# Giving the first four units of an RWKV-7 stage a prelude of their own

## The chip, the cores and the metric

The program runs on all eight cores of one Trainium2 chip. Every core does the whole layer for one prompt sequence of 2048 tokens and for four of the 32 sample tokens; the cores don't talk to each other. The time is the device time of the slowest core in microseconds (us).

## What is computed

One trunk layer: an RMS norm, three groups of dilated window attention, RWKV-7 time mixing on the same normalised input, sigmoid gates that merge the two, an output projection, and a SwiGLU FFN. The change touches only the time mixing of the prompt. Cut to what matters:

```python
xm = pf + (shifted - pf) * lw['mu_shift']          # pf: projected columns, shifted: those of the token before
r, k, v, xw, xa, xg = split_cols(xm, [B_WIDTH] * 3 + [DECAY_LORA, AAA_LORA, GATE_LORA])
log_w = -jax.nn.softplus(-(lw['w0'] + jnp.tanh(xw) @ lw['w2'])) - 0.5
decay = jnp.exp(-jnp.exp(log_w))
a = jax.nn.sigmoid(lw['a0'] + xa @ lw['a2'])
gate = jax.nn.sigmoid(xg) @ lw['g2']
kk = heads(k * lw['k_k'])
kk = kk / jnp.maximum(jnp.sqrt(jnp.sum(kk * kk, axis=-1, keepdims=True)), 1e-12)
k = k * (1.0 + (a - 1.0) * lw['k_a'])
def step(S, inp):                                  # over the tokens, one 64 x 64 state per head
    sa = jnp.einsum('bhij,bhj->bhi', S, -kk_t)
    S = S * w_t[:, :, None, :] + sa[..., None] * (kk_t * a_t)[:, :, None, :] + v_t[..., None] * k_t[:, :, None, :]
    return S, jnp.einsum('bhij,bhj->bhi', S, r_t)
```

## The kernel before, in words

Four phases run one after the other, with a barrier of all engines between them: A (norm and transposes), B (attention), D (RWKV) and E (merge, output projection, FFN). The change is in phase D, whose code is five functions, one for each engine's queue: `D_tensor` (PE), `D_scalar` (ACT), `D_vector` (DVE), `D_pool` (POOL) and `D_sync` (SP, DMA issues). Every queue runs in order. The semaphore waits are written by hand: each operation adds one to its engine's counter under a key (`DV.by("mk", e)`), and whoever needs it waits for that value (`DV.to("mk", e)`).

**Units and blocks.** D makes its rows in 32 units `e`: a unit is 512 tokens (a chunk) by 128 channels (two heads). Four units in a row (`e % 4`) are the four channel groups of one chunk; units 0 to 15 are one half of the heads, 16 to 31 the other. A unit makes the rows that the recurrence needs (`AR`, `Bf`, `Kf`, `Vf`, `rk`). The recurrence then goes in blocks `p` of 128 tokens by the four channel groups, so block 0 can begin only when units 0 to 3 are all done (`lower`, `gram_b` and `gram_k` wait for unit `p + 3`).

**One unit**, in the order of its data: PE projects r, k and v (`proj_r`, `proj_k`, `proj_v`: eight matmuls of 128 x 512 each, all of them on line 1265, the helper `mm`). ACT scales each product out of PSUM into `tmr`, `tmk`, `tmv` (`scaled`, L1761), and DVE adds the share of the token before (`mix`, L1987) into `rr`, `kq`, `Vf`. PE makes the decay and the rate from the low-rank rows `lw` (`decay`, `rate`), ACT takes the tanh of both into `dec` and `al` (L1838, L1847), DVE sums the decay over the tokens in four scans (`decay_sums`, L2041) and scales the keys into `kf` (`key_scale`, L2051). ACT squares the keys into `kk2` (L1821), PE sums them (`norm_sum`), DVE inverts the sum (`norm_floor` L2100, `norm_inverse` L2106), ACT spreads it over the columns of `kk2` (`inverse_spread`, L1828), PE turns that into PSUM (`norm_rows`, L1396), and DVE multiplies it in (`a_rows`, L1978). Between these ACT makes `gam`, `gC` and the inverse (L1858, L1868, L1875), DVE makes `gamma_keys` (L2092), `rate_keys` (L2069), `bonus_rows` (L2061) and `b_rows` (L2081), and POOL three products, `key_rows` (L1087), `r_rows` (L1098) and `k_rows` (L1109), besides the one-column copies that carry the last token over to the next chunk (`save_*`, `restore_*`, L1013 to L1080).

**Low-rank rows.** In three of each four units a low product is made as well: `low_proj(e, 0)` gives `lw` (decay and rate, needed at once), `low_proj(e, 1)` and `low_proj(e, 2)` give `xg` and `xh` for the gate, needed many steps later.

**The loop of steps.** Every queue is a loop over `t` from -8 in which the operations of several units and blocks are interleaved by hand: PE's body begins with `proj_k(t - 1)`, has `proj_v(t - 1)`, `decay(t - 1)`, `rate(t - 1)`, `norm_sum(t - 1)` and `norm_rows(t - 1)` between the steps of block `t - 5` (inverse by repeated squaring) and block `t - 6` (state and output), and ends with `low_proj(t, 1)`, `low_proj(t, 0)`, `proj_r(t)` and `lower(t - 4)`. An operation whose unit or block lies outside 0 to 31 issues nothing. So the steps up to 4 hold nothing but the rows of units 0 to 3.

**PSUM and buffers.** There are eight PSUM banks `pb[0]` to `pb[7]`. The recurrence holds banks 2 to 7; all projections, decay, rate and the turned norm share banks 0 (`E0`: r, v, rate, low 2) and 1 (`E1`: k, decay, turned norm, low 0 and 1). The rows `rr, kq, kk, kk2, dec, al, kf, gam` exist once, so unit `e` waits for the last reader of unit `e - 1` (as `decay_tanh(e)` does for `Bf` and `KT` of `e - 1`). `proj_k(e)` waits for `A` of unit `e - 1`, the last operation on bank 1.

**Loads.** `D_sync` loads the chunks of the normed input into `hc[0]` and `hc[1]`; at `t = 4` it reloads `hc[0]` with chunk 2 once unit 3 has been projected. The weights `Ws` are in place before D.

Of the kernel before, what the change touches and what calls it, by code (L numbers as in the profile page):

```python
# [81 lines left out]
def build(tables):  # L82
# [55 lines left out]
    with ExitStack() as st:  # L138
# [868 lines left out]
        def D_pool(p):  # L1007
# [35 lines left out]
            def save_r(e):  # L1043
# [15 lines left out]
            def save_k(e):  # L1059
# [15 lines left out]
            def save_v(e):  # L1075
# [3 lines left out]
                p.wait_ge(*DG.to("rsv", e))  # L1079
                p.tensor_copy(out=carry[:, 8 + e % 4:9 + e % 4], in_=tmv[:, 512:513]).then_inc(*DG.by("svv", e))  # L1080

            def key_rows(e):
# [4 lines left out]
                p.tensor_tensor(out=kf[:], in0=kq[:], in1=kf[:], op=ALU.mult).then_inc(*DG.by("k2", e))  # L1087

            def r_rows(e):
# [8 lines left out]
                p.tensor_tensor(out=AR[cg % 3][:, a_, 1, :].rearrange(b4, b=4), in0=rr[:].rearrange(b4, b=4), in1=gam[:, :, 1:129], op=ALU.mult).then_inc(*DG.by("R", e))  # L1098

            def k_rows(e):  # L1100
# [8 lines left out]
                p.tensor_tensor(out=Kf[cg % 2][:, a_, :], in0=kf[:], in1=dec[:], op=ALU.mult).then_inc(*DG.by("KT", e))  # L1109
# [61 lines left out]
            for t in range(-8, NU + 16):  # L1171
                merge_weights(t - NU - 2)
                r_rows(t - 2)
                save_low(t - 1, 1)
                restore_low(t, 2)
                kept_state(t - 7)
                save_r(t - 1)
                k_rows(t - 2)
                restore_v(t - 1)
                save_v(t - 2)  # L1180
                first_W(t - 5)
                save_low(t - 1, 2)
# [5 lines left out]
                key_rows(t - 1)  # L1188
                save_k(t - 1)
# [8 lines left out]
        def D_sync(s):  # L1198
# [64 lines left out]
        def D_tensor(pe):  # L1263
# [18 lines left out]
            def low_proj(e, k):  # L1282
# [3 lines left out]
                if k == 0:  # L1286
                    if low(e, 1):
                        pe.wait_ge(*DV.to("ml", e))
                    if e >= 1:
                        pe.wait_ge(*DV.to("A", e - 1))  # L1290
                    pass
                if k == 1:
                    if e >= 1:
                        pe.wait_ge(*DV.to("A", e - 1))
                    pass
                if k == 2:
                    if e >= 5:
                        pe.wait_ge(*DA.to("VtE", e - 5))
                    elif e >= 1:
                        pe.wait_ge(*DA.to("alT", e - 1))  # L1300
                    pass
                proj(e, 12 + k, E0 if k == 2 else E1, "Pl", e)

            def proj_r(e):
# [3 lines left out]
                if low(e, 2):  # L1308
                    pe.wait_ge(*DV.to("ml", e))
                if e >= 5:  # L1310
                    pe.wait_ge(*DA.to("VtE", e - 5))
                elif e >= 1:
                    pe.wait_ge(*DA.to("alT", e - 1))
                proj(e, e % 4, E0, "Pr", e)

            def proj_k(e):
# [3 lines left out]
                if low(e, 0):  # L1320
                    pe.wait_ge(*DV.to("ml", e))
                if low(e, 1):
                    pe.wait_ge(*DV.to("ml", e))
                if e >= 1:
                    pe.wait_ge(*DV.to("A", e - 1))
                proj(e, 4 + e % 4, E1, "Pk", e)

            def proj_v(e):
# [3 lines left out]
                pe.wait_ge(*DV.to("mr", e))  # L1332
                proj(e, 8 + e % 4, E0, "Pv", e)
# [26 lines left out]
            def decay(e):  # L1360
# [342 lines left out]
            for t in range(-8, NU + 7):  # L1703
                proj_k(t - 1)
# [5 lines left out]
                proj_v(t - 1)  # L1710
# [23 lines left out]
                norm_sum(t - 1)  # L1734
# [3 lines left out]
                norm_rows(t - 1)  # L1738
# [17 lines left out]
        def D_scalar(a):  # L1756
# [6 lines left out]
            def low_scaled(e, k):  # L1763
# [5 lines left out]
                scaled(e, 12 + k, E0 if k == 2 else E1, tml, ("Pl", "tl"))  # L1769
# [8 lines left out]
            def scaled_r(e):  # L1778
# [5 lines left out]
                scaled(e, e % 4, E0, tmr, ("Pr", "tr"))  # L1784

            def scaled_k(e):
# [5 lines left out]
                scaled(e, 4 + e % 4, E1, tmk, ("Pk", "tk"))  # L1792

            def scaled_v(e):
# [5 lines left out]
                scaled(e, 8 + e % 4, E0, tmv, ("Pv", "tv"))  # L1800
# [13 lines left out]
            def key_square(e):  # L1814
# [1227 lines left out]
```

## Time and profile before

| | us |
|---|---|
| median of the 3 runs shown (2313.4 to 2487.71) | 2321.18 |
| device time of the profiled execution | 2319.11 |
| its span on the slowest core (core 4), first to last instruction | 2317.6 |
| spans of the eight cores in it | 2290.9 to 2317.6 |
| phase D on core 4: first matmul to first matmul of E | 646.1 to 1533.3 |

All times in the rows are us from the start of the span of core 4. The profiled execution's own time is 1.5 us above its span and 2.1 us under the median.

### The profile page before, as it was taken

The page shows a single profiled execution, that of the slowest core. Times are in us where ns is not written, and L with a number is a line of the kernel's source. Part 1 is how long each engine was busy: PE and PEld are TensorE (multiplying, and loading weights), DVE is VectorE, ACT ScalarE, POOL GpSimd, SP SyncE. Part 2 cuts the span into 40 slices and gives each one's busy share as a digit, 9 for nine tenths or more (in the row PEclk, how much of TensorE's full clock was granted, in tenths as well). Part 3 has the DMA queues.
Part 4 walks back from the last instruction along what each step waited for, and adds up shares of the span by engine and source line. Part 5 has one row for each costly group of instructions (what it writes and reads, how often), then busy time and mean ns, then how long its engine had stood idle before and what let it go on. Part 6 is the DMA issues. An engine that isn't in the chain of part 4 may idle for free.

```text
span 2317.6 us, 63757 instructions; the slowest of 8 cores (2290.9 to 2317.6 us)
## 1 busy us (share of the span) xinstructions
PE 2032.0 (88%) x22795; PEld 1159.7 (50%) x22795; DVE 1267.8 (55%) x2111; ACT 1001.2 (43%) x2275; POOL 622.2 (27%) x804
## 2 busy tenths in 40 slices
PE   2788999877557899999999997789999999999998
PEld 1455444333224666566666665545444455555443
DVE  3565665787545777768878785443343422222222
ACT  5466676555324665556666664311222311111111
POOL 0344233343312434443434433210001011111000
PEclk9999999988777998989999997789999999999999
DMA  9822613531120001340110005560433265553132
GB/s 234 196 104 102 125 48 71 131 105 46 46 65 24 21 16 31 39 59 20 44 33 14 20 8 96 93 132 15 128 100 83 92 101 58 58 61 44 67 115 82
DMA packets 152175, 169.64 MB, mean 73 GB/s; under 512 B 74524, under 2 KB 120220, under 8 KB 151232
## 3 DMA queue, kind: packets, MB, share of 16 engines
q1 hardware_dynamic: 66848, 122.27, 17.0%
q0 software_dynamic: 85024, 43.29, 15.6%
q8 instruction: 194, 3.18, 0.6%
q14 instruction: 109, 0.89, 0.1%
HBM read 157.95 MB, written 50.88 MB: 90 GB/s over the span
## 4 chain that ended last, share of the span: by engine, by line
PE 70%; DVE 10%; issue 7%; DMA 4%; ACT 4%; POOL 3%; DVEq 0%; SPq 0%; ACTq 0%; POOLq 0%
PE ps L1265 26%; PE ps L2772 13%; PE ps L2650 8%; PE ps L2815 7%; PE ps L477 6%; DVE t_nr L751 3%; PE ps L2635 2%; POOL t_kb L708 2%; DMA t_Axst<-x 2%; ACT t_Pq L640 1%; PE ps L1396 1%; PE ps L507 1%; DVE t_t2k L737 1%; PE ps L2419 1%; DMA num_scr<-t_nr 1%
## 5 line engine op out<-in xcount | busy, mean ns | idle before, releaser
L1265 PE MATMUL ps<-t_hc,t_Wr 128*128 128x512 bf16 (+1 forms) x864 | 215.0, 396 | 20.3 <-DMA t_bo<-bo 16.3
L477 PE MATMUL ps<-t_W,t_hT 128*128 128x512 bf16 x768 | 193.3, 402 | 6.0 <-ACT t_Vr L676 2.1
L2874 DVE TENSOR_TENSOR t_actT<-t_sgl,ps 128x410 bf16<-128x410 f32 (+1 forms) x110 | 64.0, 582 | 233.3 <-PE ps L2772 233.3
L640 ACT ACTIVATE t_Pq<-ps,t_nm 128x256 bf16<-128x256 f32 (+1 forms) x384 | 158.8, 441 | 46.9 <-DVE t_mx L759 23.3
L2772 PE MATMUL ps<-t_hF,t_WG 128*128 128x410 bf16 (+1 forms) x880 | 170.9, 336 | 1.1 <-DMA t_WG<-w_gate 1.0
L2772 PE MATMUL ps<-t_hF,t_WU 128*128 128x410 bf16 (+1 forms) x880 | 170.9, 336 | 0.0
L2815 PE MATMUL ps<-t_Wd,t_actT 128*128 128x512 bf16 (+1 forms) x748 | 161.8, 379 | 0.0
L2824 ACT ACTIVATE t_sgl<-ps 128x410 f32<-128x410 f32 (+1 forms) x110 | 56.5, 514 | 239.4 <-PE ps L2772 239.4
L649 ACT COPY t_Pk<-ps 128x1024 bf16<-128x1024 bf16 (+1 forms) x96 | 82.4, 859 | 145.7 <-PE ps L527 145.7
L1265 PEld LDWEIGHTS ps<-t_hc,t_Wr 128*128 128x128 bf16 (+1 forms) x864 | 79.8, 101 | 118.3 <-issue 41.3
L1978 DVE TENSOR_TENSOR t_NW<-ps,t_NW 128x512 bf16<-128x512 f32 x128 | 88.3, 690 | 89.4 <-ACT t_NW L1913 64.7
L1265 PE MATMUL ps<-t_NW,t_Lt 64*64 64x128 bf16 (+1 forms) x2560 | 108.8, 230 | 28.9 <-issue 7.8
L477 PEld LDWEIGHTS ps<-t_W,t_hT 128*128 128x128 bf16 x768 | 91.7, 126 | 78.4 <-issue 27.4
L2650 PE MATMUL ps<-t_hc,t_Wg 128*128 128x512 bf16 x512 | 123.5, 397 | 3.4 <-SPq L162 3.4
L2772 PEld LDWEIGHTS ps<-t_hF,t_WG 128*128 128x128 bf16 x880 | 85.0, 97 | 68.3 <-issue 1.4
L2772 PEld LDWEIGHTS ps<-t_hF,t_WU 128*128 128x128 bf16 x880 | 85.2, 97 | 68.0 <-issue 0.3
L2815 PEld LDWEIGHTS ps<-t_Wd,t_actT 128*128 128x128 bf16 (+1 forms) x748 | 72.4, 97 | 89.1 <-issue 0.9
L1265 PEld LDWEIGHTS ps<-t_NW,t_Lt 64*64 64x64 bf16 x2560 | 85.3, 117 | 51.8 <-issue 48.7
L706 POOL TENSOR_TENSOR t_qb<-t_t1q,t_t2q 128x512 bf16<-128x512 f32 x48 | 64.5, 1343 | 166.1 <-DVE t_t2q L737 166.1
L1920 ACT CAST t_Lt<-ps 128x512 bf16<-128x512 f32 x160 | 94.6, 591 | 26.3 <-PE ps L1265 26.3
L1913 ACT CAST t_NW<-ps 128x512 bf16<-128x512 f32 x128 | 74.9, 585 | 68.8 <-PE ps L1265 68.2
L708 POOL TENSOR_TENSOR t_kb<-t_t1k,t_t2k 128x512 bf16<-128x512 f32 x48 | 60.8, 1267 | 161.2 <-DVE t_dm L768 73.2
(377 smaller groups left out, 4333.3 us busy)
## 6 DMA issues: line engine op xcount, KB each, us to landing
t_hc<-hT_scr SPq DMA_DIRECT2D x12, 1024.0 KB, 8.9
kv_p<-t_kv SPq DMA_DIRECT2D x21, 512.0 KB, 2.7
num_scr<-t_nr SPq DMA_DIRECT2D x32, 264.0 KB, 3.0
t_nr<-num_scr SPq DMA_DIRECT2D x16, 528.0 KB, 3.8
t_Axst<-x SPq DMA_DIRECT2D x16, 512.0 KB, 12.6
t_Rx<-x SPq DMA_DIRECT2D x16, 512.0 KB, 5.0
x_scr<-t_Rx SPq DMA_DIRECT2D x16, 512.0 KB, 3.3
t_Yx<-x_scr SPq DMA_DIRECT2D x16, 512.0 KB, 4.4
```

The lines of the kernel that those rows point to most:

```text
L477: ins = pe.matmul(pb[M1_ if j == 1 else M0_], lhsT=hT[:, kc, tok0:tok0 + d * 127 + 1:d], rhs=W3[k % 2][j][:, kc, :], start=(kc == 0), stop ...
L640: ins = a.activation(out=Pq[u][:, hh, c0:256], in_=pb[4 + 2 * u + hh % 2][:, hh // 2 * 256 + c0:hh // 2 * 256 + 256], func=AF.Exp, scale=0 ...
L649: a.copy(out=Pk[u][:, :, k0:2, :], in_=pbh[T0_].rearrange("p (h k q) -> p h k q", h=4, k=2)[:, :, k0:2, :]).then_inc(*BA.by("PT", b, u))
L708: p.tensor_tensor(out=kb[t % 2][:], in0=t1k[:], in1=t2k[:], op=ALU.add).then_inc(*BG.by("kb", t))
L751: v.tensor_reduce(out=row[:, 0, 520 + 4 * u:524 + 4 * u].rearrange("p (j e) -> p e j", e=2), in_=sc[:, :, :, c0:256], axis=AX.X, op=ALU.ma ...
L1265: return pe.matmul(out, lhsT=lhsT, rhs=rhs, start=start, stop=stop, skip_group_check=True)
L1913: a.copy(out=NW[:, :, 0, :], in_=S01[:, :, 0, :]).then_inc(*DA.by("N", p, k))
L1920: a.copy(out=Lt[:].rearrange("p g t -> p (g t)"), in_=S2[:, :]).then_inc(*DA.by("L", p, k))
L1978: return v.tensor_tensor(out=out, in0=in0, in1=in1, op=op)
L2650: ins = pe.matmul(pb[j], lhsT=W[:, kc, c0:c0 + 128], rhs=src[:, kc, :], start=(kc == 0), stop=(kc == nk - 1), skip_group_check=True)
L2772: ins = pe.matmul(pb[2 * (k % 2) + j][:, 0:n_], lhsT=W[f % 2][:, kc, :], rhs=hF[:, kc, hc0:hc0 + n_], start=(kc == 0), stop=(kc == 7), ski ...
L2815: ins = pe.matmul(pb[4 + 2 * (q % 2) + hf][0:nrow(i), :], lhsT=actT[:, f, i * 128:i * 128 + nrow(i)], rhs=Wd[:, f, hf * 512:(hf + 1) * 512 ...
```

## The change

Units 0 to 3 (`FIRST = 4`) leave the loops. Every engine gets a prelude in front of its loop, and the loops start at `t = 4` and pass -1 (nothing) for a unit below 4 (`rest`). In the prelude each product has a PSUM bank of its own (r 0, k 1, v 2, decay 3, rate 4, turned norm 5, low 7, with the norm sums in bank 6 as before), and the eight row buffers exist twice, the second set in buffers that block 0 and unit 8 need only later (`yt[0..6]` and `AR[2]`). So a unit of the prelude waits for the last readers of unit `e - 2`. `low_proj(1, 1)` and `low_proj(2, 2)` move behind the four units. The reload of `hc[0]` at `t = 4` also waits for `low_proj(2, 2)`. In the prelude only unit 0's `restore_*` are done, as the column they set stays zero for the first chunk. One memset is added (`gam_b`), and ten one-column memsets of POOL (L1015) are no longer issued; apart from that the instructions are the same ones in another order.

```diff
+        FIRST = 4
+        gam_b = AR[2][:].rearrange("p a s t -> p (a s t)").bitcast(F32)[:, 0:516].rearrange("p (b t) -> p b t", b=4)
+        pairs = {"rr": (rr[:], yt[0][:]), "kq": (kq[:], yt[1][:]), "kk": (kk[:], yt[2][:]), "kk2": (kk2[:], yt[3][:]),
+                 "dec": (dec[:], yt[4][:]), "al": (al[:], yt[5][:]), "kf": (kf[:], yt[6][:]), "gam": (gam[:], gam_b)}
+        def row(name, e):
+            return pairs[name][e % 2 if e < FIRST else 0]
+        def before(e):
+            return e - 2 if e < FIRST else e - 1
+        def bank(name, e):
+            if e < FIRST:
+                return {"r": 0, "k": 1, "v": 2, "dec": 3, "al": 4, "D2": 5, "low": 7}[name]
+            return {"r": E0, "k": E1, "v": E0, "dec": E1, "al": E0, "D2": E1, "low": E0 if e % 4 == 2 else E1}[name]
+        def restored(e):
+            return 0 if e < FIRST else e
+        def rest(e):
+            return e if e >= FIRST else -1
...
# POOL
-            for t in range(-8, NU + 16):
+            restore_low(0, 0)
+            restore_k(0)
+            restore_r(0)
+            restore_v(0)
+            save_low(0, 0)
+            for e in range(FIRST):
+                save_k(e)
+                save_r(e)
+                save_v(e)
+                key_rows(e)
+                r_rows(e)
+                k_rows(e)
+            save_low(1, 1)
+            save_low(2, 2)
+            for t in range(FIRST, NU + 16):
...
# SP
                     for k_ in ("Pr", "Pk", "Pv"):
                         s.wait_ge(*DP.to(k_, t - 1))
+                    if t == FIRST:
+                        s.wait_ge(*DP.to("Pl", 2))
...
# PE
             def proj_r(e):
...
-                if low(e, 2):
+                if e > FIRST and low(e, 2):
                     pe.wait_ge(*DV.to("ml", e))
-                if e >= 5:
+                if e > FIRST:
                     pe.wait_ge(*DA.to("VtE", e - 5))
                 elif e >= 1:
-                    pe.wait_ge(*DA.to("alT", e - 1))
-                proj(e, e % 4, E0, "Pr", e)
+                    pe.wait_ge(*DV.to("mr", e - 1))
+                proj(e, e % 4, bank("r", e), "Pr", e)
             def proj_k(e):
...
+                if e >= FIRST:
+                    if low(e, 0) or low(e, 1):
+                        pe.wait_ge(*DV.to("ml", e))
                     pe.wait_ge(*DV.to("A", e - 1))
-                proj(e, 4 + e % 4, E1, "Pk", e)
+                elif e >= 1:
+                    pe.wait_ge(*DV.to("mk", e - 1))
+                proj(e, 4 + e % 4, bank("k", e), "Pk", e)
...
             def norm_rows(e):
...
-                else:
-                    pe.wait_ge(*DA.to("decT", e))
+                elif e >= 1:
+                    pe.wait_ge(*DV.to("A", e - 1))
...
-            for t in range(-8, NU + 7):
-                proj_k(t - 1)
+            low_proj(0, 0)
+            for e in range(FIRST):
+                proj_k(e)
+                if e:
+                    decay(e)
+                    rate(e)
+                proj_r(e)
+                if e == 0:
+                    decay(e)
+                    rate(e)
+                if e:
+                    norm_rows(e - 1)
+                proj_v(e)
+                norm_sum(e)
+            low_proj(1, 1)
+            low_proj(2, 2)
+            norm_rows(FIRST - 1)
+            for t in range(FIRST, NU + 7):
+                proj_k(rest(t - 1))
...
# ACT
-            for t in range(-8, NU + 16):
+            low_scaled(0, 0)
+            scaled_k(0)
+            low_tanh(0, 0)
+            for e in range(FIRST):
+                if e:
+                    scaled_k(e)
+                    decay_tanh(e)
+                    rate_tanh(e)
+                scaled_r(e)
+                key_square(e)
+                if e == 0:
+                    decay_tanh(e)
+                    rate_tanh(e)
+                scaled_v(e)
+                gamma(e)
+                gamma_end(e)
+                gamma_inv(e)
+                inverse_spread(e)
+            low_scaled(1, 1)
+            low_scaled(2, 2)
+            for t in range(FIRST, NU + 16):
...
# DVE
-            for t in range(-8, NU + 7):
+            low_mix(0, 0)
+            for e in range(FIRST):
+                mix_k(e)
+                mix_r(e)
+                decay_sums(e)
+                key_scale(e)
+                if e:
+                    a_rows(e - 1)
+                    b_rows(e - 1)
+                mix_v(e)
+                norm_floor(e)
+                norm_inverse(e)
+                rate_keys(e)
+                gamma_keys(e)
+                bonus_rows(e)
+            low_mix(1, 1)
+            low_mix(2, 2)
+            a_rows(FIRST - 1)
+            b_rows(FIRST - 1)
+            for t in range(FIRST, NU + 7):
```

In every function of a unit, `if e:` with a wait for `e - 1` becomes `if before(e) >= 0:` with a wait for `before(e)`, and a row buffer or bank is named by `row` and `bank`; the waits that `proj_v`, `decay`, `rate` and `low_proj` have in the prelude are for the last reader of their own bank (`mv`, `decT`, `alT` of unit `e - 1`, and `ml` of the low product before).

## Rows read from the trace of the kernel before

**Rows 1.** Windows view, core 4: busy us and count per engine, granted clock, DMA, rate

```profile
core 4: us, PE busy (x) PEld busy (x) DVE busy (x) ACT busy (x) POOL busy (x), PEclk, DMA share, GB/s
646.05:723.04 76.99, 49.06 (x184) 22.59 (x185) 37.70 (x67) 26.16 (x44) 16.14 (x39) 0.74 0.12 35
723.04:1540.00 816.96, 735.25 (x14544) 488.57 (x14544) 593.49 (x994) 457.25 (x875) 312.14 (x453) 0.89 0.20 39
```

**Rows 2.** The same view: first matmuls of D, the ones after, and unit 3

```profile
646.05:649.50 3.45, 3.41 (x9) 1.21 (x10) 0.47 (x6) 0.00 (x0) 0.00 (x0) 0.50 1.04 305
649.50:655.30 5.80, 5.55 (x25) 2.11 (x23) 2.25 (x3) 2.63 (x5) 0.56 (x5) 0.99 0.36 98
704.10:723.04 18.94, 11.33 (x41) 5.57 (x40) 9.62 (x17) 5.90 (x10) 3.55 (x9) 0.68 0.19 56
```

**Rows 3.** Chain of waits through unit 3: start us, us, what

```profile
704.28 3.43 PE ps L1265 x8
707.80 0.70 ACT t_tmr L1761
...
711.54 0.70 ACT t_tmv L1761
712.40 0.76 DVE t_Vf L1987
...
713.30 1.23 PE ps L1265 x4
714.67 0.70 ACT t_al L1847
...
720.97 1.10 PE ps L1396 x4
722.23 0.70 DVE t_AR L1978
722.93 0.14 issue
723.06 11.42 PE ps L1265 x96
```

**Rows 4.** Groups of 646 to 723 us: busy us, mean ns of one, idle before

```profile
L2041 DVE TENSOR_TENSOR_SCAN t_dec<-t_cst,t_dec 128x128 f32<-128x128 f32 x16 | 9.7, 663 | 0.0
L1265 PE MATMUL ps<-t_bo,t_kk 128*128 128x2 f32 x32 | 5.5, 292 | 0.0
...
L1087 POOL TENSOR_TENSOR t_kf<-t_kq,t_kf 128x512 f32<-128x512 f32 x4 | 5.1, 1270 | 18.7 <-DVE t_kf L2051 18.7
...
L2092 DVE SCALAR_TENSOR_TENSOR t_kk<-t_kq,t_nkk,t_gam 128x512 f32<-128x512 f32 x4 | 4.6, 1143 | 2.4 <-ACT t_gC L1868 2.4
...
L1987 DVE SCALAR_TENSOR_TENSOR t_rr<-ps,t_omm_c,t_tmr 128x512 f32<-128x512 f32 x4 | 3.0, 752 | 4.7 <-ACT t_tmr L1761 4.7
...
L2069 DVE SCALAR_TENSOR_TENSOR t_al<-t_al,t_kq 128x512 f32<-128x512 f32 x4 | 2.7, 684 | 0.0
...
L1828 ACT COPY t_kk<-t_dinv 128x512 f32<-128x512 f32 x4 | 2.4, 605 | 0.0
...
L2051 DVE TENSOR_SCALAR t_kf<-t_al,t_cols,t_c2ka 128x512 f32<-128x512 f32 x4 | 2.2, 546 | 9.5 <-ACT t_al L1847 9.5
```

**Rows 5.** Scans and `gamma_keys` in the whole trace: ns min/median/max

```profile
L2041 DVE TENSOR_TENSOR_SCAN t_dec<-t_cst,t_dec x128: 390/398/1448, 659.8 to 1397.2; 128x128 f32<-128x128 f32 x128
...
L2092 DVE SCALAR_TENSOR_TENSOR t_kk<-t_kq,t_nkk,t_gam x32: 730/751/1773, 663.1 to 1400.6; 128x512 f32<-128x512 f32 x32
```

**Rows 6.** Timeline: start us, us, engine, line, what, count

```profile
731.84 1.90 PE L1265 MATMUL ps<-t_hc,t_Wr 128*128 128x512 bf16 x8
...
739.83 1.51 DVE L2041 TENSOR_TENSOR_SCAN t_dec<-t_cst,t_dec 128x128 f32<-128x128 f32 x4
```

**Rows 7.** The matmuls of `lower` on cores 5 and 6: first to last start

```profile
L1265 PE MATMUL ps<-t_Bf,t_AR x512: 186/193/238, 724.6 to 1480.6; 64*64 64x64 bf16 x171
...
L1265 PE MATMUL ps<-t_Bf,t_AR x512: 186/193/259, 721.3 to 1459.1; 64*64 64x64 bf16 x171
```

More of the change, by code:

```diff
@@ L1187, in D_pool @@
                 restore_k(t)
-                key_rows(t - 1)
-                save_k(t - 1)
+                key_rows(rest(t - 1))
+                save_k(rest(t - 1))
                 restore_low(t, 1)
@@ L1709, in D_tensor @@
                 turn_state(t - 7)
[L1710 removed]
+                proj_v(rest(t - 1))
                 state(t - 6, 0)
@@ L1717, in D_tensor @@
                     late_gate(LAST)
-                last_tokens(t - 1)
+                last_tokens(rest(t - 1))
                 gram_k(t - 5)
-                decay(t - 1)
-                rate(t - 1)
+                decay(rest(t - 1))
+                rate(rest(t - 1))
                 step_L(t - 5, 2)
@@ L1844, in rate_tanh @@
                 a.wait_ge(*DP.to("al", e))
-                if e:
-                    a.wait_ge(*DV.to("Bf", e - 1))
-                a.activation(out=al[:], in_=pb[E0][:, :], func=AF.Tanh, scale=0.5, bias=ha0[:, 4 * hh + a_:4 * hh + a_ + 1]).then_inc(*DA.by("alT", e))
+                if before(e) >= 0:
+                    a.wait_ge(*DV.to("Bf", before(e)))
+                a.activation(out=row("al", e), in_=pb[bank("al", e)][:, :], func=AF.Tanh, scale=0.5, bias=ha0[:, 4 * hh + a_:4 * hh + a_ + 1]).then_inc(*DA.by("alT", e))
             def gamma(e):
@@ L1998, in low_mix @@
                     v.wait_ge(d_xgo, 32)
-                mix(e, 12 + k, E0 if k == 2 else E1, low_dst(e, k), tml, ("tl", "rsl", "ml"))
+                mix(e, 12 + k, bank("low", e), low_dst(e, k), tml, ("tl", "rsl", "ml"))
             def low_half(e, k):
@@ L2010, in mix_r @@
                     return
-                if e:
-                    v.wait_ge(*DG.to("R", e - 1))
-                    v.wait_ge(*DV.to("rk", e - 1))
-                mix(e, e % 4, E0, rr[:], tmr, ("tr", "rsr", "mr"))
+                if before(e) >= 0:
+                    v.wait_ge(*DG.to("R", before(e)))
+                    v.wait_ge(*DV.to("rk", before(e)))
+                mix(e, e % 4, bank("r", e), row("rr", e), tmr, ("tr", "rsr", "mr"))
             def mix_k(e):
@@ L2018, in mix_k @@
                     return
[L2019 to L2024 removed]
+                if before(e) >= 0:
+                    v.wait_ge(*DA.to("kk2", before(e)))
+                    v.wait_ge(*DG.to("k2", before(e)))
+                    v.wait_ge(*DV.to("B0", before(e)))
+                    v.wait_ge(*DV.to("A0", before(e)))
+                mix(e, 4 + e % 4, bank("k", e), row("kq", e), tmk, ("tk", "rsk", "mk"))
             def mix_v(e):
@@ L2279, in D_vector @@
             v.memset(cst[:, 3:4], 1.0).then_inc(*DV.by("ones"))
+            v.memset(gam_b, 1.0).then_inc(*DV.by("gam1b"))
             v.memset(gam[:], 1.0).then_inc(*DV.by("gam1"))
```

185 lines of the change are left out of this document (87 added, 98 removed).

## The prediction

> **What bounds the kernel now.** I first looked at where phase D stands and what its stretches look like. The windows view shows two different stages [rows 1]: from the first matmul at 646.05 to 723.04 us, where units 0 to 3 are made, PE is busy 49.1 of 77.0 us (64%), DVE 37.7, ACT 26.2, POOL 16.1, at a granted clock of 0.74; from there to the end of D PE is busy 735 of 817 us (90%) at 0.89. So the loop proper is bound by PE, and the change doesn't touch its content. The first 77 us are bound by nothing: no engine is full. The chain of waits says why [rows 3]. In unit 3 it goes PE (k, 3.43 us), ACT, DVE, ACT, DVE, PE (decay and rate, 1.23), ACT, and after the scans the turned norm (PE, 1.10) and DVE's `t_AR`; only then the next PE piece starts, at 723.06. Two engines or three stand still at each link, as bank 1 is held until `A` of the unit before. The window of unit 3 is 18.94 us long with 11.3 us of PE and 9.6 of DVE in it [rows 2]. The step before 723.06 is also what releases the rest: from there the chain is one PE piece of 11.42 us, so that D's later steps follow PE [rows 3]. Any us taken off the 77 moves the whole rest of D, and E behind its barrier, by as much.
>
> **What the change does, part by part.**
>
> *Prices.* Eight projection matmuls take 3.43 us when the clock is down [rows 3] and 1.90 when it is up [rows 6]. Decay and rate take 1.23 and the turned norm 1.10 us of PE [rows 3], the norm sum 5.5 / 4 = 1.4 [rows 4]. On DVE a mix is 0.75, `key_scale` 0.55, rows like `rate_keys` 0.68, and four scans 1.51 where POOL is idle [rows 4, 6].
>
> *DVE in one unit.* Three mixes 2.25, scans 1.5, `key_scale` 0.5, five row operations (`A0`, `B0`, `rk`, `A`, `Bf`) at 0.6 to 0.66 from start to start 3.2, the two small ones 0.4: 7.9 us. To this comes what POOL costs it. A scan has a median of 398 ns in the whole trace but a mean of 663 in this stretch, and `gamma_keys` 751 against 1143 [rows 4, 5]; both run there beside a POOL product of 1.27 us. That is 4 x 0.27 + 0.39 = 1.5 us per unit already now, and I keep this figure: 9.4 us. A check from the other side: DVE's 37.7 us less 0.8 of constants and 2.2 of low mixes, plus the `rk` and `Bf` of unit 3 that fall after the window, is 36.2, or 9.0 per unit [rows 1, 4].
>
> *PE in one unit.* Clock up: 3 x 1.90 + 1.23 + 1.4 + 1.1 = 9.4 us, or 8.0 if the pieces join without their tails. Clock down: 3 x 3.43 + 3.7 = 14.0 us.
>
> *Which waits are left.* With a bank per product `proj_k(e)` waits for `mk` of unit e - 1 and no longer for `A`. ACT's queue still holds `scaled_k(e + 1)` behind `inverse_spread(e)`, which waits for DVE's inverse. From that inverse the ring is: spread 0.61, four ACT operations of about 0.6 (k, two tanh, r), the mix 0.75, scans 1.5, `key_scale` 0.5, `A` and `Bf` 1.3 with some of POOL's share, the v mix 0.75, and 0.4 for the two small ones: 9.0 to 9.5 us with four hand-overs of 0.15 to 0.2. While it runs DVE does `rate_keys`, `gamma_keys` and `bonus_rows` of unit e. So DVE, PE at the upper clock and this ring want 9.4, 8.0 to 9.4 and 9.0 to 9.5; three things so close collide at times, and I take 9.6 us per unit.
>
> *The sum.* Unit 0 can't be overlapped: low product 3.45 at the lower clock [rows 2], k and r 1.9 to 2.0 each, decay and rate 1.23 (at 654.8), tanh, scans, `key_scale`, v mix, inverse, three row operations with POOL's 1.5: DVE is done with it at about 662.0. The clock was up in just this place before, 0.99 from 649.5 to 655.3 [rows 2]. Units 1 to 3: 3 x 9.6 = 28.8, to 690.8. Then what has been moved behind: `low_mix(1, 1)` 0.75, `low_proj(2, 2)` 2.0 (it waits for that mix; `low_proj(1, 1)` is long done), ACT's scaling 0.7, `low_mix(2, 2)` 0.75, `A` of unit 3 0.7, hand-overs 1.0; the turned norm lies beside them. Without this tail `A` would come some 2 to 3 us sooner. Here 5.9, so `low_proj(4, 0)` starts at 696.7 + 0.3 = 697.0 instead of 723.06: **26 us less**.
>
> *Costed at nothing.* The memset of `gam_b` (of the size of a row operation at most) lies in the wait for the constants, which ends when PE's does, as the first matmul comes at 646. The ten POOL memsets that go are off the chain. POOL's order: `save_k(e + 1)` is now behind `k_rows(e)`, which waits for the inverse decay; POOL's unit is 3 x 1.27 + 0.6 = 4.4 us of 9.6, so `scaled_k` of the next unit finds `svk` done; if not, the ring gets longer by up to 1.3 us a unit (4 us in all, in the range). SP: the reload of `hc[0]` waits for `low_proj(2, 2)`, which is still sooner than unit 3 is projected today, and the chunk is wanted four steps later. `proj_r(4)` waits for `mr` of unit 3, done long before. The loop's first matmuls ran partly at the lower clock, and will after the tail too: a gain of 0 to 2.5 us, taken as 0.
>
> *To the time.* 2321.2 (median; the profiled execution is at 2319.1, 2.1 below it) less 26 is **2295 us**, 1.1%. The instructions and so the cost of the later stages are the same.
>
> *Beside a page.* The stretched scans and `gamma_keys` [rows 4, 5] stand beside a rule of the Trainium skill, "SBUF — State Buffer", section "Who interferes with whom": a DVE instruction with two SBUF inputs contends with a GpSimd instruction that reads SBUF. By that rule more overlap between the two engines speaks against this change, as the third rival does; the trace agrees in kind.
>
> **Rivals.**
>
> 1. *More than that.* POOL's products fall beside mixes and `A`, which read PSUM, and PE's pieces join: 660.2 for unit 0, 3 x 8.5, tail 6.0: 691.7, 31 us less, **2290** or a little under. For it: in the loop the scans do run at 398 ns [rows 5]. Against: `b_rows` follows `key_scale` at a distance of 0.6 us, just when POOL starts on `kf`.
> 2. *PE at the lower clock.* If its short gaps keep the clock down, PE is the bound: 646.1 + 3.45 + 4 x 14.0 less one turned norm, 704.5, then low 1 and low 2 at 3.43 each and 2.7 to `A`: 714, 9 us less, **2312**. For it: the stretch ran at 0.74 [rows 1]. Against: gaps of 5 us went before the low rows, and PE would be busy 8 to 9 of 9.6 us, as in the loop at 0.89 [rows 1].
> 3. *POOL's whole products on DVE.* All of 3 x 1.27 us per unit lengthens DVE: 11.7 per unit, 664 + 35 + 6: 705, 18 us less, **2303**. Today only 1.5 of 3.8 are paid.
> 4. *The loop gives it back* (the other side). PE reaches the loop in another rhythm and the granted clock of 723 to 1540 falls. Two cores with the same instructions need 756.0 and 737.8 us from the first to the last `lower` [rows 7], so the rhythm is worth up to 18 us. The gain is gone where PE's 735 us grow by 26, at a clock of 0.89 x 735 / 761 = 0.86. At 0.84 they grow by 44: 2321 - 26 + 44 = **2339**. Against it: the slowest core is already one with a long loop.
> 5. *It doesn't do what it says*: one queue's order keeps the units in a row, 17 to 19 us each; within 5 us of **2321**.
>
> **How the numbers follow.** My forecast (20 to 31 us less, 2290 to 2301) gets 0.60, rival 1 (below 2290) 0.10, rival 2 0.10, rival 3 0.10, rival 4 0.06, rival 5 0.04. The range is 2281 to 2313: it holds the forecast, rivals 2 and 3 and most of rival 1, whose lower part takes in some 8 us of the rhythm of rival 4 in the good direction. A change of over 2% (46 us) is about what a measurement of this kernel can tell from none; no case sums to that, as even a prelude that costs 31 us (two thirds of PE's lower-clock work left out) would be needed. So faster 0.04, same 0.93, slower 0.03.
>
> **What would show it.** Right: the stretch from the first matmul of D to `low_proj(4, 0)` is 48 to 54 us instead of 77; units 1 to 3 are 9 to 10.5 us apart at the `t_kq` mixes; DVE is busy over 85% of the time between; the granted clock of the stretch is above 0.85; the loop is as long as before within 5 us. Wrong: a granted clock near 0.6 and PE with no gaps (rival 2); scans of 0.6 us and more throughout (rival 3); a loop 20 us longer (rival 4); PE waiting on a tanh or on `t_AR` in each unit (rival 5). The prediction falls if the fill is over 65 us long, or the rest of the span grows.

## The result and the profile after

The changed kernel took 2298.51 us (median of 6 runs, 2289.09 to 2486.2) against 2321.85 for the kernel before (6 runs, 2313.4 to 2487.71): ratio 0.9888, 95% interval 0.9848 to 0.9927. Three executions (2487.71 before; 2438.58 and 2486.2 changed, in which one half of the chip ran at a lower clock) are slow ones, which pull the medians up and which the ratio leaves out. The medians are 23 us apart, and the changed one is 3.5 us above the predicted 2295; by the ratio the change is worth 26 us (17 to 35 by its interval), where 26 were forecast. Both are inside the 2% that count as the same. The profiled execution after took 2296.74 us, its slowest core is core 1 (span 2295.2 us).

Windows view of the changed kernel, core 1, from D's first matmul to the start of `low_proj(4, 0)`: start to the first `t_kq` mix, the three distances from one such mix to the next, unit 3 up to the end of its `bonus_rows`, and the tail. It answers to [rows 1, 2]. "Beat" below is the distance between the `t_kq` mixes of two units behind unit 0's, where nothing of the start is in it any more.

```profile
core 1: us, PE busy (x) PEld busy (x) DVE busy (x) ACT busy (x) POOL busy (x), PEclk, DMA share, GB/s
649.01:700.51 51.50, 42.11 (x185) 18.97 (x185) 39.10 (x70) 25.93 (x44) 21.13 (x29) 0.86 0.13 35
649.01:655.85 6.84, 6.84 (x22) 2.60 (x23) 1.25 (x9) 1.55 (x3) 0.18 (x1) 0.66 0.68 188
655.85:665.73 9.88, 9.88 (x51) 4.68 (x50) 8.39 (x14) 8.00 (x14) 5.57 (x7) 1.00 0.08 28
665.73:674.92 9.19, 8.76 (x46) 4.25 (x45) 9.04 (x16) 5.65 (x10) 4.95 (x7) 1.00 0.00 1
674.92:684.12 9.20, 7.78 (x33) 3.37 (x31) 9.05 (x17) 5.29 (x10) 4.81 (x6) 0.81 0.00 1
684.12:693.63 9.51, 4.69 (x28) 2.60 (x26) 9.15 (x17) 4.76 (x8) 4.72 (x6) 0.87 0.01 3
693.63:700.51 6.88, 4.16 (x13) 1.46 (x13) 2.21 (x5) 0.68 (x1) 0.90 (x3) 0.68 0.14 32
```

The 77.0 us of the kernel before are 51.5 here (50.9 on core 4, from 641.07 to 691.98, and in the mean of the eight cores, where the kernel before has 77.2). DVE is busy 9.04 of 9.19 us in a middle beat: the row-making has found an engine that is full, where before none was. PE's busy time falls from row to row (9.9, 8.8, 7.8, 4.7 us), and the granted clock, 1.00 in the first two of these, is below that later (0.81, 0.87, and 0.68 in the tail). Unit 3's 9.5 us hold a wait of 0.22 us for ACT. The sum of the parts is 16.7 + 9.2 + 9.2 + 9.5 + 6.9 = 51.5.

Groups of the changed kernel, core 1, 649 to 700 us, shapes apart. They answer to [rows 4]; `L2116` are the scans, `L2144` `rate_keys`, `L2156` `b_rows`, `L2136` `bonus_rows`.

```profile
L2144 DVE SCALAR_TENSOR_TENSOR t_yt<-t_yt 128x512 f32<-128x512 f32 x2 | 3.5, 1727 | 0.1
L1120 POOL TENSOR_TENSOR t_AR<-t_yt,t_AR 128x512 bf16<-128x512 f32 x2 | 3.3, 1626 | 0.0
...
L2156 DVE SCALAR_TENSOR_TENSOR t_Bf<-t_al,t_cols,t_dec 128x512 bf16<-128x512 f32 x2 | 3.0, 1509 | 0.0
...
L2116 DVE TENSOR_TENSOR_SCAN t_dec<-t_cst,t_dec 128x128 f32<-128x128 f32 x8 | 2.7, 401 | 0.4 <-ACT t_dec L1893 0.4
...
L2136 DVE SCALAR_TENSOR_TENSOR t_rk<-t_yt,t_hrk 128x512 bf16<-128x512 f32 x2 | 1.5, 740 | 0.0
```

POOL's share of DVE has moved. Each operation has one row for the even and one for the odd units; those shown are of units 1 and 3, and for the scans and `b_rows` of units 0 and 2. The scans, 663 ns each before, run at 401; `rate_keys`, 684 before, takes 1727, and `b_rows` 1509 against 740 for `bonus_rows`, an operation of the same form. In unit 2 `rate_keys` is as long (1.73 us); in unit 0 `gamma_keys` (1.67 us) and `bonus_rows` (1.75) are the stretched ones.

The chain of waits of the changed kernel, core 1, through the tail (start us, us, what):

```profile
693.70 0.67 DVE t_xg L2062
694.38 0.14 issue
694.51 3.59 PE ps L1303 x8
698.18 0.69 ACT t_tml L1816
...
699.03 0.06 DVE t_xh L2062
...
699.70 0.68 DVE t_AR L2053
700.37 0.14 issue
700.51 5.51 PE ps L1303 x21
```

`low_proj(2, 2)` starts only when the mix of low product 1 is done, as both use bank 7, 5.7 us after PE's last matmul (3.9 to 4.4 on six of the cores), and takes 3.59 us, the price of the lower clock [rows 3]: 0.51 was granted over it. Only after its scaling and mix comes `t_AR`, the `A` of unit 3.

**Where the time went.** First starts of groups on each core give four stages; means of eight cores in each kernel's profiled execution. "Fill" here ends at the first matmul of `lower`, "rows" at the last write of `Bf` (unit 31), "rest of D" at E's first matmul.

| us | start of D | fill | rows | rest of D | E | mean span |
|---|---|---|---|---|---|---|
| before | 644.0 | 83.2 | 669.5 | 126.9 | 783.0 | 2306.6 |
| changed | 644.7 | 55.4 | 668.0 | 133.0 | 782.6 | 2283.7 |
| changed, profiled again (e10) | 644.6 | 55.5 | 666.0 | 130.5 | 784.5 | 2281.2 |
| old banks and order in a prelude (e4) | 644.2 | 83.7 | 672.0 | 131.0 | 784.0 | 2314.9 |

The fill is 27.8 us shorter. The loop, as long as it makes rows, is not longer (1.5 and 3.5 us less, one core differs from another by up to 15). But 4 to 6 us are given back in the last 130 us of D, and e4, which saves nothing in the fill, is 4 us longer there as well.

Much of this is the same matmuls at a lower clock. The windows view of "rest of D", core 4, of the kernel before and then of the changed one:

```profile
core 4: us, PE busy (x) PEld busy (x) DVE busy (x) ACT busy (x) POOL busy (x), PEclk, DMA share, GB/s
1405.83:1533.26 127.43, 90.23 (x1813) 63.45 (x1814) 63.55 (x98) 38.47 (x75) 32.01 (x36) 0.73 0.54 100
...
1367.38:1501.31 133.93, 98.08 (x1813) 68.12 (x1814) 63.59 (x98) 38.35 (x75) 32.01 (x36) 0.67 0.50 95
```

In the mean of the eight cores PE is busy 92.6 us there before, at a granted clock of 0.72, and idle for 34.4; in the changed kernel it is busy 96.6 at 0.68 and idle 36.4, and when profiled again busy 94.4 at 0.71 and idle 36.2. So of the 6.1 us of the first profile 4.0 are matmuls that take longer at the lower clock, of the 3.6 of the second 1.8.

### The profile page after: what moved, and what is told of

The parts are those of the page before. It is cut to its first block, busy times and chain, and to the rows that moved or that the text cites. A ratio compares the mean times of both kernels' runs of the same rounds, so it can differ in the third digit from the quotient of the medians.

```text
span 2295.2 us, 63713 instructions; the slowest of 8 cores (2270.5 to 2295.2 us)
## 1 busy us (share of the span) xinstructions
PE 2026.3 (88%) x22795; PEld 1153.8 (50%) x22795; DVE 1267.6 (55%) x2112; ACT 999.7 (44%) x2275; POOL 625.6 (27%) x793
## 3 DMA queue, kind: packets, MB, share of 16 engines
q1 hardware_dynamic: 66848, 122.27, 16.7%
## 4 chain that ended last, share of the span: by engine, by line
PE 71%; DVE 10%; issue 8%; ACT 4%; DMA 4%; POOL 3%; DVEq 0%; SPq 0%; ACTq 0%; POOLq 0%
PE ps L1303 27%; PE ps L2867 13%; PE ps L2745 8%; PE ps L2910 7%; PE ps L477 6%; DVE t_nr L751 3%; PE ps L2730 2%; POOL t_kb L708 2%; DMA t_Axst<-x 1%; ACT t_Pq L640 1%; PE ps L1434 1%; PE ps L507 1%; DMA num_scr<-t_nr 1%; PE ps L2514 1%; DVE t_t2k L737 1%
## 6 DMA issues: line engine op xcount, KB each, us to landing
t_Axst<-x SPq DMA_DIRECT2D x16, 512.0 KB, 12.2
```

## The experiments

**1. POOL's share and PE's.** In e1 POOL's three products of units 0 to 3 are memsets, so that POOL reads nothing beside DVE; in e2 `proj_r`, `proj_k` and `proj_v` of these units use 4 of the 8 pieces.

```diff
-                p.tensor_tensor(out=row("kf", e), in0=row("kq", e), in1=row("kf", e), op=ALU.mult)...
+                if e < FIRST:
+                    p.memset(row("kf", e), 0.5)...
...
# e2
+                n_kc = 4 if e < FIRST and lt < 12 else 8
-                for kc in range(8):
+                for kc in range(n_kc):
```

> Fill = first matmul of D to first matmul of `lower`: 83.2 us in the kernel before, 55.4 in the changed one (means of 8 cores). Here POOL's three products in units 0 to 3 are memsets of the same tiles (their values are left out), so POOL reads nothing beside DVE. Theory (DVE and the ring through it set the beat of 9.2 us, 1.5 to 1.8 of it lent to POOL): `rate_keys` and `b_rows` fall from 1.5-1.7 us to 0.7, beat 7.5 to 8, fill 49 to 51. Rival (PE is the bound): beat and fill as they are, 54 to 56.

> The r, k and v projections of units 0 to 3 sum only four of their eight pieces (half of the contraction is left out), so PE has some 2.6 us less per unit. Theory (DVE sets the beat): only unit 0 gets shorter, by 2 to 4 us, units 1 to 3 stay 9 to 9.5 apart, fill 51 to 54. Rival (PE is the bound): every unit 2 us and more shorter, fill 44 to 47. If the clock falls because PE is idler, its pieces take as long as now and nothing changes.

Measured (e1 to e4 ran once each): e1 2284.47 us, fill 50.1, the `t_kq` mixes 7.73, 9.06 and 8.02 us apart, where the changed kernel has 9.87, 9.20 and 9.20. Timeline of e1, core 7, DVE, the mix of r in unit 1 and then unit 2:

```profile
665.32 0.75 DVE L2071 SCALAR_TENSOR_TENSOR t_yt<-ps,t_omm_c,t_tmr 128x512 f32<-128x512 f32 x1 [1.58 <-ACT t_tmr L1825]
...
672.05 0.74 DVE L2071 SCALAR_TENSOR_TENSOR t_kq<-ps,t_omm_c,t_tmk 128x512 f32<-128x512 f32 x1
673.33 0.75 DVE L2071 SCALAR_TENSOR_TENSOR t_rr<-ps,t_omm_c,t_tmr 128x512 f32<-128x512 f32 x1 [0.54 <-ACT t_tmr L1825]
...
676.31 0.74 DVE L2165 SCALAR_TENSOR_TENSOR t_Bf<-t_yt,t_cols 128x512 bf16<-128x512 f32 x1
...
678.14 0.69 DVE L2153 SCALAR_TENSOR_TENSOR t_al<-t_al,t_kq 128x512 f32<-128x512 f32 x1
...
680.07 0.75 DVE L2071 SCALAR_TENSOR_TENSOR t_yt<-ps,t_omm_c,t_tmk 128x512 f32<-128x512 f32 x1
```

`b_rows` is back to 0.74 and `rate_keys` to 0.69: POOL's reads cost 0.8 + 1.0 = 1.8 us per unit, and 2.1 in unit 0 (9.87 - 7.73). The last beat falls by 1.2 only, as DVE now waits 0.54 us for ACT: 8.02 - 0.54 + 1.8 is 9.3, the 9.2 of the changed kernel. The beat before it hardly falls, to 9.06, outside the 7.5 to 8 that were expected: DVE waits 1.58 us for r of unit 1, and behind ACT it is PE that is late, which has no gap from 648.75 to 681.8 (7.6 us from the decay of unit 1 to that of unit 2). e2 took 2279.62 us; its fill is 53.3 and its beat is unchanged, though 12 matmuls of each unit are gone. Timeline of e2, core 6, DVE:

```profile
663.82 0.74 DVE L2063 SCALAR_TENSOR_TENSOR t_yt<-ps,t_omm_c,t_tmk 128x512 f32<-128x512 f32 x1
...
673.02 0.74 DVE L2063 SCALAR_TENSOR_TENSOR t_kq<-ps,t_omm_c,t_tmk 128x512 f32<-128x512 f32 x1
...
682.21 0.74 DVE L2063 SCALAR_TENSOR_TENSOR t_yt<-ps,t_omm_c,t_tmk 128x512 f32<-128x512 f32 x1
```

So PE is not the bound of the beat as it stands; DVE with POOL's share is. But e1 shows that PE comes right behind it. What of e2's time lies outside the fill (from there to E it was 11 us shorter) was not explained.

**2. Banks or row sets.** e3 keeps the banks but has one set of row buffers, and `a_rows` and `b_rows` of a unit inside it; e4 keeps both row sets but shares the banks and waits as before, with the old order of PE, ACT and DVE inside a unit. The late low products stay in both.

```diff
# e3
-            return pairs[name][e % 2 if e < FIRST else 0]
+            return pairs[name][0]
...
-                if e:
-                    a_rows(e - 1)
-                    b_rows(e - 1)
...
+                if e < FIRST - 1:
+                    a_rows(e)
+                    b_rows(e)
# e4
-            if e < FIRST:
-                return {"r": 0, "k": 1, "v": 2, "dec": 3, "al": 4, "D2": 5, "low": 7}[name]
...
-                    pe.wait_ge(*DV.to("mk", e - 1))
+                    pe.wait_ge(*DV.to("A", e - 1))
```

> Own banks and the prelude stay, the row buffers exist once again (each unit waits for the last readers of the one before, and `a_rows`, `b_rows` of a unit go to its end so that this can't block). Theory (the banks are most of it): the tanh of the decay now waits for `Bf` of the unit before, the beat gets 1 to 2.5 us longer, fill 58 to 64. Rival (the second set of rows is what lets units overlap): 70 and more.

> Two sets of rows and the late low products stay, the banks are the old two with their old waits and the old order inside a unit. Theory (the banks are most of it): units stay 16 to 18 us apart, fill 75 to 82, near the 83.2 of before. Rival (the second set of rows is most of it): 65 or less.

Measured: e3 2308.87 us, fill 65.5, units 11.1, 12.1 and 13.5 us apart on core 0 (up to 13.8 on others); e4 2328.1 us, fill 83.7. Timeline of e3, core 0, DVE:

```profile
665.27 0.74 DVE L2062 SCALAR_TENSOR_TENSOR t_kq<-ps,t_omm_c,t_tmk 128x512 f32<-128x512 f32 x1
667.51 0.75 DVE L2062 SCALAR_TENSOR_TENSOR t_rr<-ps,t_omm_c,t_tmr 128x512 f32<-128x512 f32 x1 [1.50 <-ACT t_tmr L1816]
...
677.38 0.75 DVE L2062 SCALAR_TENSOR_TENSOR t_kq<-ps,t_omm_c,t_tmk 128x512 f32<-128x512 f32 x1
```

Timeline of e4, core 0, DVE:

```profile
654.46 0.75 DVE L2049 SCALAR_TENSOR_TENSOR t_rr<-ps,t_omm_c,t_tmr 128x512 f32<-128x512 f32 x1 [1.06 <-ACT t_tmr L1806]
...
672.18 0.75 DVE L2049 SCALAR_TENSOR_TENSOR t_yt<-ps,t_omm_c,t_tmr 128x512 f32<-128x512 f32 x1 [1.58 <-ACT t_tmr L1806]
...
690.06 0.75 DVE L2049 SCALAR_TENSOR_TENSOR t_rr<-ps,t_omm_c,t_tmr 128x512 f32<-128x512 f32 x1 [1.58 <-ACT t_tmr L1806]
```

With shared banks the units are 17.7 and 17.9 us apart by these mixes, and the fill is 83.7 against 83.2. It compares with the kernel before only in the sum, as the low products lie elsewhere; but from the `t_kq` mix of unit 2 to that of unit 3, where neither kernel has one, it is 17.4 us against 17.5, so the second row set buys nothing. The banks, with the waits and the order that they allow, buy 83.2 - 65.5 = 17.7 us (with the late low products in it, which cost), and only then does the second row set buy 65.5 - 55.4 = 10.1. Banks, waits and order were not taken apart. e3's fill is 1.5 us above its expected range, e4's 1.7.

**3. The tail.** In e5 PE makes `low_proj(1, 1)` at the end of unit 1, and ACT and DVE scale and mix it in unit 2. `low_proj(2, 2)` stays behind PE's four units, but no longer has to wait for a late mix of product 1, and its own mix comes behind `b_rows` of unit 3.

```diff
# DVE; PE, ACT and POOL likewise
-            low_mix(1, 1)
-            low_mix(2, 2)
+                if e == 2:
+                    low_mix(1, 1)
             a_rows(FIRST - 1)
             b_rows(FIRST - 1)
+            low_mix(2, 2)
```

> `low_proj(1, 1)` moves to the end of unit 1 and `low_proj(2, 2)` ahead of nothing but the last turned norm, their scalings and mixes follow where ACT and DVE wait, and `a_rows(3)`, `b_rows(3)` come before `low_mix(2, 2)`. Theory (the wait low 1, mix, low 2, mix, `A` is a tail of its own): fill 55.4 less 3 to 5, so 50.5 to 52.5. Rival (the tail only fills a time in which `A` of unit 3 would be late anyway): within 1 us of 55.4. The time of the whole moves by 4 us, less than a run can tell.

Measured: ratio 0.9876 (0.9844 to 0.9908), fill 51.9, 3.5 us under the changed kernel. Timeline of e5, core 6, PE and DVE at the end of the fill:

```profile
686.57 3.40 PE L1304 MATMUL ps<-t_hc,t_Wr 128*32 128x512 bf16 x8
...
692.29 0.74 DVE L2138 SCALAR_TENSOR_TENSOR t_rk<-t_yt,t_hrk 128x512 bf16<-128x512 f32 x1
692.95 0.67 DVE L2055 TENSOR_TENSOR t_AR<-t_yt,ps 128x512 bf16<-128x512 f32 x1
...
693.77 5.22 PE L1304 MATMUL ps<-t_hc,t_Wr 128*128 128x512 bf16 x16 [2.20 <-DVE t_AR L2055]
```

`low_proj(2, 2)` still takes 3.40 us, with no idle time just before it but at a granted clock of 0.53, and now beside DVE's work; `A` follows `bonus_rows` at once. One low mix (0.66) has moved into a beat. So the tail cost 3.5 us net.

**4. DVE's share or the ring.** The ring is the closed chain of waits that the prediction worked out: from DVE's inverse over ACT's spread and its next scalings and tanh back to DVE. e6 puts `b_rows(e - 1)` behind the small norm operations of unit `e`, so that the inverse, which the ring starts from, comes sooner. e8 does the same and also times POOL: `k_rows(e - 1)` beside the mix of v, `r_rows(e)` behind `bonus_rows`. e9 is e5 and e8 together.

```diff
# e6, DVE
                     a_rows(e - 1)
-                    b_rows(e - 1)
                 mix_v(e)
                 norm_floor(e)
                 norm_inverse(e)
+                if e:
+                    b_rows(e - 1)
# e8, POOL besides
                 save_v(e)
+                if e:
+                    p.wait_ge(*DV.to("kf", e))
+                    k_rows(e - 1)
                 key_rows(e)
+                p.wait_ge(*DV.to("rk", e))
                 r_rows(e)
-                k_rows(e)
+            k_rows(FIRST - 1)
```

> DVE does `mix_v` and the inverse of unit e before `b_rows` of unit e - 1, so the inverse comes 1.4 us sooner. If the ring over the inverse (spread, four ACT operations, mix, scans) set the beat, it falls from 9.2 to 8 and the fill to 51 to 52. If DVE's own work with POOL's share sets it, the beat stays within 0.4 us of 9.2 and the fill within 1.5 us of 55.4, as `b_rows` or `rate_keys` still meets a POOL product.

> As e6, and POOL's products are held back so that they run beside DVE operations that read PSUM: `k_rows` of unit e - 1 after `kf` of unit e, `r_rows` after `bonus_rows` (beside the next two mixes). Nothing is left out. Theory (what POOL costs DVE is 1.8 us of each 9.2): beat 8.1 to 8.5, fill 51 to 53. Rival (the held products delay the next unit more than they free): 55 and more.

> e5 and e8 together. If the tail and the lent time are two separate terms, they add: fill 46.5 to 49. If they share a cause, it is no better than the better of the two. Time: 2298 less 7 to 9, about 2290; 0.985 to 0.986 of the kernel before.

Measured: e6 ratio 0.9911 (0.9883 to 0.9939), fill 55.6, beat 9.20; e8 0.9892 (0.9837 to 0.9947), fill 52.5 (52.3 on cores 0 to 3); e9 0.9877 (0.9836 to 0.9919), fill 48.9. Timeline of e6, core 3, DVE:

```profile
666.85 1.56 DVE L2156 SCALAR_TENSOR_TENSOR t_Bf<-t_al,t_cols,t_dec 128x512 bf16<-128x512 f32 x1
668.33 1.75 DVE L2144 SCALAR_TENSOR_TENSOR t_yt<-t_yt 128x512 f32<-128x512 f32 x1
...
671.33 0.74 DVE L2062 SCALAR_TENSOR_TENSOR t_kq<-ps,t_omm_c,t_tmk 128x512 f32<-128x512 f32 x1
...
680.53 0.74 DVE L2062 SCALAR_TENSOR_TENSOR t_yt<-ps,t_omm_c,t_tmk 128x512 f32<-128x512 f32 x1
```

Timeline of e9, core 1, DVE and POOL in unit 1:

```profile
662.86 0.75 DVE L2068 SCALAR_TENSOR_TENSOR t_yt<-ps,t_omm_c,t_tmr 128x512 f32<-128x512 f32 x1 [1.37 <-ACT t_tmr L1821]
...
665.59 1.27 POOL L1131 TENSOR_TENSOR t_Kf<-t_kf,t_dec 128x512 bf16<-128x512 f32 x1 [0.23 <-POOL t_carry L1102]
665.84 0.74 DVE L2068 SCALAR_TENSOR_TENSOR t_Vf<-ps,t_omm_c,t_tmv 128x512 bf16<-128x512 f32 x1
...
666.82 1.26 POOL L1109 TENSOR_TENSOR t_yt<-t_yt 128x512 f32<-128x512 f32 x1
666.92 1.71 DVE L2162 SCALAR_TENSOR_TENSOR t_Bf<-t_al,t_cols,t_dec 128x512 bf16<-128x512 f32 x1
...
668.56 0.68 DVE L2150 SCALAR_TENSOR_TENSOR t_yt<-t_yt 128x512 f32<-128x512 f32 x1
```

e6 gives the ring about 1.5 us and the beat stays at 9.20, with the same two stretched operations: the ring isn't the bound either. With POOL timed, `k_rows` falls beside the mix of v, which reads PSUM and stays at 0.74; only one DVE operation is stretched (`b_rows`, 1.71). The `t_kq` mixes of e8 are 7.93, 9.75 and 8.35 us apart: the first distance is 1.9 shorter than in the changed kernel, as nothing but `rate_keys` (0.90) is stretched in unit 0, the second is 0.55 longer, as DVE waits 1.37 us for r of unit 1 (the same wait is in e9's rows above), and only the last shows the 8.1 to 8.5 that were expected. So part of what POOL no longer costs is lost to a wait, as in e1, and 2.9 us of the fill remain. e5's 3.5 and e8's 2.9 us add up in e9: 6.5 us.

**5. Do the us of the fill reach the end?** The changed kernel and the edits of e5 and e9 once more, in one comparison (e10, e11, e12).

> The changed kernel itself once more, beside the two variants of the same call, so that their whole times stand in one comparison. Theory (the fill's 28 us reach the end, less 4 to 5 that the loop gives back): ratio to the kernel before 0.988 to 0.991; fill from the first matmul of D to the first of `lower` 54 to 57 us. Rival (the loop's 4.6 us were scatter of one profiled execution and the whole 28 us arrive): 0.9875 or less.

> The two late low products inside unit 2's share of the prelude, as before; only the whole time is asked now. If the fill's 3.5 us reach the end, the ratio is 0.0015 under that of the changed kernel of this call; if what comes after gives them back, the two are equal. Fill 51 to 52.5 us.

> The low products inside and POOL's products timed beside ScalarE's work, as before; only the whole time is asked now. If the fill's 6.5 us reach the end, the ratio is 0.0028 under that of the changed kernel of this call; if given back, equal. Fill 47 to 50.5 us.

| | fill, us | ratio to before (95%) | mean span of the cores, us (executions) |
|---|---|---|---|
| before | 83.2 | | 2304.3 (9) |
| e10 | 55.5 | 0.9905 (0.9886 to 0.9925) | 2282.1 (4) |
| e11 | 51.5 | 0.9891 (0.9867 to 0.9916) | 2279.5 (4) |
| e12 | 48.5 | 0.9893 (0.9874 to 0.9912) | 2276.2 (6) |

The ratios go by the slowest core, and their intervals overlap. The mean over the eight cores, which scatters by 1.6 to 3.5 us from one execution to the next, tells more: e12's fill is 7.0 us shorter than e10's, and 5.9 us of it (2.0 standard error) are in the mean span, so most or all of it reaches the end. The step from before to e10 is 22.2 us in the mean span (1.9) for 27.7 of fill: about 5 us are given back, as in the first table. The other comparison, in which the kernel before has a mean span of 2307.6 (8), says the same: e5, e6, e8 and e9 are 28.1, 22.9, 26.3 and 30.1 us below it (2 to 4 executions each) for 31.3, 27.6, 30.7 and 34.3 us of fill. So 3 to 5 us are given back each time, and not more where more was saved. The expectation of e10 is met (0.9905); those of e11 and e12 for the ratio can't be decided by it.

Where these us are is narrowed down, not explained. In e4, whose fill is as long as before, the rest of D has PE busy for 95.5 us at 0.69 and idle for 35.5, and the mean span is 8.3 us longer than before. So the loss does not need time to have been saved, as far as one execution of each can say. Nor does every kernel with the prelude have it: e2 has 127.1 us there, busy 92.0 at 0.72, nearly the 126.9 of the kernel before. Of the idle time, the waits that the profile calls "issue" (nothing shown to wait for) take 10.0 us before and 12.6, 12.0 and 12.2 in the changed kernel, e10 and e4, and the rest of the idle time hardly changes. What lowers the clock in this stretch is open: no run changed the form alone, and the kernel before was profiled once.

## Why the prediction was right, and where it was off

*The bound.* That no engine was full is in the rows; that the shared banks, with their waits (that for `A` among them) and the order that they force, set the distance, is shown by e4: with them come 17.4 to 18.3 us per unit and the old fill. The prediction treated banks and row sets as one; they are worth 17.7 and 10.1 us, in this order only.

*Unit 0*: 15.9 us forecast, 16.7 measured on core 1. POOL's share is larger there, 2.1 us against 1.5, as `gamma_keys` and `bonus_rows` fall beside it.

*The beat*: 9.6 forecast, 9.2, 9.2 and 9.5 measured (the last with a wait for ACT in it). Three things were said to lie so close that they collide: DVE 9.4, PE up to 9.4, the ring 9.0 to 9.5. DVE bounds it: e2 takes half of the projection matmuls away and e6 some 1.5 us of the ring, and neither moves it. That the others are close is right too: freed of POOL's share, DVE waits for ACT and PE in e1 and e8, and beats of 9.06 and 9.75 us come back. POOL's share was put at 1.5 us, kept from the scans and `gamma_keys` [rows 4, 5]; it is 1.8, on `b_rows` and `rate_keys`. The size was near by luck, the place was not: the argument that the same operations would be hit had no ground, since it hangs on what lies beside a POOL product. That `b_rows` would be hit was said only against rival 1.

The stretched operations agree with the rule of the Trainium skill that the prediction cites ("SBUF — State Buffer", section "Who interferes with whom"): with POOL's reads taken away in e1, both go back to 0.74 and 0.69 us.

*The tail*: 6.2 forecast (5.9 and the 0.3 up to `low_proj(4, 0)`), 6.9 measured: here the size of a term was wrong. It had `low_proj(2, 2)` at 2.0 us, and it took 3.59; the mixes, the scaling, `A` and the hand-overs took 3.3 instead of 4.2. The clock had fallen while PE waited. Idle time just ahead of it is not needed for that, as e5 pays 3.40 without; in e9, where 1.00 was granted over it on three cores, it took 1.90 there. The prediction itself priced eight matmuls at 3.43 when the clock is down and took the other price here. It also put the loss from the moved low products at 2 to 3 us; e5 measures 3.5.

*The sum*: 77.0 to 50.9 forecast, 77.0 to 51.5 measured on core 1: -0.9 for the beats, +0.8 for unit 0 and +0.7 for the tail, so the errors nearly cancel, which is luck. The mean of the eight cores, 77.2 to 50.9, has the 26 us of the forecast.

*Costed at nothing*, and the steps that failed. "The instructions and so the cost of the later stages are the same" does not hold: the instructions are the same, but the rest of D costs 4 to 6 us more, about half or more of it because its 1813 matmuls run at a lower granted clock (90.2 us busy at 0.73 before, 98.1 at 0.67 after, core 4). In the other direction, the loop's first matmuls, a gain of 0 to 2.5 us taken as 0, gave 1.4: from `low_proj(4, 0)` to the first matmul of `lower` it is 6.0 us before and 4.6 after (means). So the profiled executions have 27.8 us of fill and 22.9 in the mean span. That the whole time still fits the forecast does not show these terms to be nothing: an interval of 17 to 35 us holds 22 as well as 26.

*The rivals.* PE at the lower clock (2) is out: 0.86 was granted over the stretch and e2 leaves the beat alone. POOL's whole products on DVE (3): 1.8 of 3.8 us are paid. The loop gives it back (4): about a sixth of it does, and in part as that rival said, by the clock, though only in the last 130 us of D; up to the last `Bf` the granted clock is 0.94 in both kernels (means). A unit-by-unit row (5) is what e4 shows, and the change isn't that. Rival 1, the faster one, is what e9's order reaches: 48.9 us of fill, though 3.5 of the 6.5 us that it gains over the changed kernel are the tail's.

## What to carry to other kernels

Before a pipeline is full, look for what one unit holds that the next one wants: PSUM banks shared by a unit's products, one of them released only by the last operation of the chain, made units 18 us long with no engine over 64% busy. Free the tightest resource first, since a second set of buffers behind a shared bank was worth nothing, and 10 us once the banks were apart.

When the overlap is there, the full engine sets the beat, and its time is the sum of its operations as they run beside the others. Order the other engine's operations so that they fall beside the PSUM reads, and keep work that isn't urgent away from the end of the fill: these two were worth 6.5 us of fill without any work taken out. Check then what comes next: the freed engine may only wait for the one behind it. And don't take later stages for unchanged because their instructions are: ask what clock they will be granted.

## What was not expected of the hardware

POOL and DVE did not slow each other evenly; they took turns. Timeline of the changed kernel, core 1, DVE and POOL in unit 1:

```profile
669.04 1.27 POOL L1109 TENSOR_TENSOR t_yt<-t_yt 128x512 f32<-128x512 f32 x1 [0.67 <-DVE t_yt L2126]
...
669.36 1.50 DVE L2156 SCALAR_TENSOR_TENSOR t_Bf<-t_al,t_cols,t_dec 128x512 bf16<-128x512 f32 x1
...
670.27 1.63 POOL L1120 TENSOR_TENSOR t_AR<-t_yt,t_AR 128x512 bf16<-128x512 f32 x1
...
671.86 1.26 POOL L1131 TENSOR_TENSOR t_Kf<-t_yt 128x512 bf16<-128x512 f32 x1
671.94 1.73 DVE L2144 SCALAR_TENSOR_TENSOR t_yt<-t_yt 128x512 f32<-128x512 f32 x1
```

`b_rows` ends at 670.86, 0.55 us after POOL's product has ended (670.31), and POOL's next one, 1.18 us long when alone (in e8 and before), ends at 671.90, 1.04 after `b_rows`. `rate_keys` starts 0.08 us after a POOL product and takes 1.73 us instead of 0.69: it ends 0.55 us after that product. So in these rows the price is not a percentage: it is what is left of the product that is running, less 0.14 to 0.19 us, 1.04 us where it had just begun. In e1, where POOL only writes, nothing is stretched, and in e9 the mix of v, with one input in PSUM, isn't either.

"Who interferes with whom" in "SBUF — State Buffer" of the Trainium skill says that the two engines share one port pair as an exclusive lock, that a DVE instruction with two SBUF inputs contends with a GpSimd instruction that reads SBUF but not with one that only writes, and of DVE's two-port modes that whoever issues first keeps the pair for the whole instruction. The rows agree, and show the same taking of turns for operations of DVE with two SBUF inputs.
